# Loads ahead of two stages, finer positions and alternating key and value pages in the output stage of a hybrid decoder step

### What is the reference?

```python
def stick_breaking_block(q, k, v, bias, q_pos, k_pos):
    z = jnp.einsum('bqhd,bkhd->bhqk', q.astype(f32), k.astype(f32)) / math.sqrt(SB_HEAD_DIM)
    z = z + bias.astype(f32)[None, :, None, None]
    mask = k_pos[None, :] < q_pos[:, None]
    log_keep = jnp.where(mask, jax.nn.log_sigmoid(-z), 0.0)
    suffix = lax.cumsum(log_keep, axis=3, reverse=True) - log_keep
    a = jnp.where(mask, jnp.exp(jax.nn.log_sigmoid(z) + suffix), 0.0)
    return jnp.einsum('bhqk,bkhd->bqhd', a, v.astype(f32))
...
    mix = jnp.concatenate([pool_y, sb.reshape(B, L, SB_WIDTH)], axis=-1) * jax.nn.silu(gate.astype(f32))
    y = h + mix.astype(h.dtype) @ w_out
```

### Which lines change?

1. **Loads ahead of C.** A class `Ahead` allocates, before B, the buffers that C reads first: constants, `table`, four of the eight page slots (`pg_held`), and `aT`, `left`, `own`, `xn`, which hold the eight raw weight slices until C overwrites them. B's SP loads the constants behind the store of half 1, the weights behind that of half 2, pages 0 and 2 behind that of half 3; B's POOL loads pages 1 and 3 at the start of pair 2. C's ACT issues no loads any more.
2. **Positions.** Position 0 (key group 0) stands alone. Tiles 0 and 1 have eight positions each, behind an eighth of a projection (`FINE`); tiles 2 to 14 four each.
3. **Alternation.** Key groups 0 to 18 are at positions 0 to 18. Then value groups 0 to 12 (batch 0) at 19, 21, ..., 43 take turns with key groups 19 to 31 (batch 1) at 20, 22, ..., 44. Value groups 13 to 15 follow at 45 to 47, nothing at 48, value groups 16 to 31 at 49 to 64. Tile 2 is positions 17 to 20, tiles 3 to 8 are 21 to 44, tile 9 is 45 to 48, tiles 10 to 13 are 49 to 64, tile 14 has no sample work.
4. **Side work spread.** Splits of the next tile, residual, squares, norm and copies stand between the positions of a tile instead of at its ends; stores and the next x go with them. The sample tile is projected at step 15 and prompt tile 15 last; the sums by token stand inside tile 14.
5. **Loads ahead of F.** `AheadF` holds F's constants, the sample's rows and weight slice 0; E's SP loads them at slot 16 of 32. F's SP loads o and h1 of tile 0 first, then slices 1 to 7; ACT casts slice 0 before it splits o.

```diff
+class Ahead:
...
+        self.GB, self.HELD = 4, 4
+        self.GROUPS = DB // self.GB
+        self.NK = PAST + NS
+        self.aT = sb("aT", [P, self.GROUPS, NPG + 1, P])
+        self.left = sb("left", [P, self.NK + 1])
+        self.own = sb("own", [P, self.GROUPS, W0])
+        self.xn = sb("xn", [P, DM])
...
+    def load_pages(self, eng, io, odd):
+        for n in range(odd, self.HELD, 2):
+            phys = eng.value_load(self.table[0:1, n * NPG:n * NPG + 1], min_val=0, max_val=io["cache_k"].shape[1] - 1)
+            eng.dma_start(self.pg_held[:, n, :], io["cache_k"][0, bass.ds(phys, 1), :, :, :].rearrange(
+                "o p h d -> p (o h d)")).then_inc(self.s_page[n], 16)
...
+    def w_raw(self, k):
+        if k < 4:
+            return self.aT[:, :, :, :].rearrange("p g j i -> p (g j i)")[:, k * DM:(k + 1) * DM]
+        if k < 6:
+            return self.left[:, (k - 4) * DM:(k - 3) * DM]
+        return self.own[:, :, :].rearrange("p g n -> p (g n)") if k == 6 else self.xn[:, :]
...
                         chunk(1, half)
+                    if half == 2:
+                        sp.dma_start(ahead.table[:, :], io["page_table"].rearrange("b n -> (b n)").unsqueeze(0)).then_inc(
+                            ahead.s_table, 16)
+                        load_all(sp, ahead.s_in, ahead.loads)
+                    if half == 3:
+                        for k in range(KC):
+                            sp.dma_start(ahead.w_raw(k), io["w_out_even"][0, k * P:(k + 1) * P, :]).then_inc(ahead.s_w, 16)
+                    if half == 4:
+                        sp.wait_ge(ahead.s_table, 16)
+                        ahead.load_pages(sp, io, 0)
...
                 buf, at = left_of(t, lo)
+                if pr == 2 and t == j == hh == 0:
+                    pool.wait_ge(ahead.s_table, 16)
+                    ahead.load_pages(pool, io, 1)
...
+        FINE = 2
+
+        def subs(j):
+            return 2 if j < FINE else 1
+
+        k_at = {p: p for p in range(NPG + 3)}
+        k_at.update({NPG + 4 + 2 * i: NPG + 3 + i for i in range(NPG - 3)})
+        v_at = {NPG + 3 + 2 * i: i for i in range(NPG - 3)}
+        v_at.update({max(k_at) + 1 + i: NPG - 3 + i for i in range(3)})
+        v_at.update({max(k_at) + 5 + i: NPG + i for i in range(NPG)})
+        last_k = {g: max(p for p in k_at if k_at[p] // NPG == g) for g in range(GROUPS)}
+        ends = max(v_at)
+        order = [("k", k_at[p]) if p in k_at else ("v", v_at[p]) for p in sorted(list(k_at) + list(v_at))]
...
+
+        def scored(p):
+            return k_at.get(p - 1)
...
+            load_x(0)
+            load_x(1)
+            next_group(sp, 0, 0)
+            p = 1
+            for j in range(NT - 1):
+                for i in range(4):
+                    for _ in range(subs(j)):
+                        next_group(sp, p, 0)
+                        p += 1
+                    if i == 0:
+                        sp.wait_ge(s_mlo, 2 * j + 2)
+                        sp.wait_ge(s_mhi, 2 * j + 1)
+                        load_mix(j + 2)
+                    if i == 1 and j >= 2:
+                        store_xT(j - 2)
+                    if i == 1 and j >= 1:
+                        store_h1(j - 1)
+                    if i == 3 and j >= 1:
+                        next_x(j - 1)
+            store_xT(SAMPLE - 2)
+            store_h1(SAMPLE - 1)
+            next_x(SAMPLE - 1)
+            store_xT(SAMPLE - 1)
+            store_h1(SAMPLE)
+            store_xT(SAMPLE)
...
+                if scored(p) is not None:
+                    score(scored(p))
+                if v_group(p) is not None:
+                    sum_values(v_group(p))
...
-                    sample_work(4 * t + i)
-                if t > 0:
-                    turn_xn(t - 1)
-            pe.wait_ge(s_own, GROUPS)
-            for pr in range(H0 // 2):
-                for g in range(GROUPS):
-                    mm = pe.matmul(p_z[:, pr * NS:(pr + 1) * NS], own[:, g, pr * P:(pr + 1) * P],
-                                   to_token[:, g * NS:(g + 1) * NS], start=(g == 0), stop=(g == GROUPS - 1))
-            mm.then_inc(s_tok, 1)
+                    for part in range(subs(j)):
+                        n = KC // 2 // subs(j)
+                        at = KC // 2 * (i % 2) + part * n
+                        project(j, i // 2, range(at, at + n))
+                        sample_work(p)
+                        p += 1
+                    if j == NT - 2 and i == 2:
+                        by_token()
+                if j >= 1:
+                    turn_xn(j - 1)
+            for n in range(2):
+                project(SAMPLE, n, range(KC))
+            turn_xn(SAMPLE - 1)
             for n in range(2):
                 project(NT, n, range(KC))
...
+            def split_w(ks):
+                for k in ks:
+                    act.activation(w_hi[:, k, :], ahead.w_raw(k), ACT.Copy).then_inc(s_whi, 1)
...
+            sample_work(0)
+            act.wait_ge(s_w, 16 * KC)
+            split_w(range(2))
+            m_hi(0, 0)
+            m_hi(0, 1)
+            split_w(range(2, 4))
+            p = 1
+            for j in range(NT - 1):
                 for i in range(4):
-                    sample_work(4 * t + i)
-                if t > 0:
-                    x_out(t - 1)
-                norm(t)
-            m_hi(NT)
-            x_out(NT - 1)
+                    for part in range(subs(j)):
+                        sample_work(p)
+                        if p < 3:
+                            split_w(range(2 * p + 2, 2 * p + 4))
+                        if p == 3:
+                            act.wait_ge(s_wlo, KC)
+                        p += 1
+                    if i == 0 and j >= 2:
+                        x_out(j - 2)
+                    if i == 1 and j >= 1:
+                        squares(j - 1)
+                    if i in (1, 2) and j < NT - 2:
+                        m_hi(j + 1, i - 1)
+                    if i in (2, 3) and j == NT - 2:
+                        m_hi(SAMPLE, i - 2)
+                    if i == 2 and j >= 1:
+                        norm(j - 1)
+            x_out(SAMPLE - 2)
...
                 if real(w + LA) and (w + LA) % SW == SW - 1:
                     gather((w + LA) // SW)
+                if w == NW // 2:
+                    load_all(sp, ahead.s_in, ahead.loads)
...
+        self.loads += [(self.ident[:, :], const("ident")), (self.own[:, :], const("own_batch")),
+                       (self.own_cols[:, :, :], const("own_cols").rearrange("p (b t) -> p b t", t=NS)),
+                       (self.mask[:, :], const("mask_tri_samp", NS, NS)), (self.strict[:, :], const("strict_samp", NS, NS)),
+                       (self.g_o[:, :], io["o_norm"].rearrange("o e -> e o")),
+                       (self.w_first[:, :], io["w_out_odd"][0, 0:P, :])]
+        self.s_in = nc.alloc_semaphore(name="F_loaded")
...
+            return state[:, k, :, :].rearrange("p h d -> p (h d)") if k else ahead.w_first[:, :]
 
...
 
-            for k in range(H1):
+            load(0)
+            for k in range(1, H1):
                 sp.dma_start(w_raw(k), io["w_out_odd"][0, k * P:(k + 1) * P, :]).then_inc(s_w[k], 16)
-                if k == 0:
-                    load(0)
             load(1)
             for b in range(DB):
-                sp.wait_ge(s_wlo, b + 1)
+                if b > 0:
+                    sp.wait_ge(s_wlo, b + 1)
                 sp.dma_start(state[:, b, :, :], io["state_delta"][0, b, :, :, :].rearrange("h k v -> k h v")).then_inc(
                     s_state, 16)
 
...
-            for n in range(4):
-                act.dma_start(src[:, n, :, :], io["strips"][n * H1:(n + 1) * H1, :, SEQ:SEQ + NS].rearrange(
-                    "h p t -> p h t")).then_inc(s_src, 16)
-            load_all(act, s_in, loads)
-
             def o_split(t):
...
 
-            o_split(0)
+            act.wait_ge(s_in, n_in)
             for k in range(H1):
-                act.wait_ge(s_w[k], 16)
+                if k > 0:
+                    act.wait_ge(s_w[k], 16)
+                if k == 1:
+                    o_split(0)
                 act.activation(w_hi[:, k, :], w_raw(k), ACT.Copy).then_inc(s_whi, 1)
...
-    stage_b(nc, io, cat)
-    stage_c(nc, io, cat)
+    with ExitStack() as ctx:
+        ahead = Ahead(nc, io, cat, ctx)
+        stage_b(nc, io, cat, ahead)
+        stage_c(nc, io, cat, ahead)
     with nc.sbuf_tensor("gd", [P, 6, NT + 1, H1], F32) as gd:
         with nc.sbuf_tensor("ba", [2 * H1, SEQ + NS], F32) as ba:
             stage_d(nc, io, cat, ba)
             stage_g(nc, io, cat, ba, gd)
-        stage_e(nc, io, cat, gd)
-        stage_f(nc, io, cat, gd)
+        with ExitStack() as ctx:
+            ahead = AheadF(nc, io, cat, ctx)
+            stage_e(nc, io, cat, gd, ahead)
+            stage_f(nc, io, cat, gd, ahead)
 
 
```

436 lines of the change are left out of this document (213 added, 223 removed).

### What does the profiler show before the change?

How to read it: one execution, slowest core, us unless ns; L and a number is a source line. 1 busy time by engine, 2 the same in 40 slices (tenths; PEclk the granted TensorE clock), 3 DMA queues, 4 the chain that set the end, 5 groups by cost and what they waited for, 6 DMA issues and landing times. The chain is left out here.

```text
span 3273.2 us, 53842 instructions
## 1 busy us (share of the span) xinstructions
PE 2982.2 (91%) x19892; PEld 2614.0 (80%) x19892; DVE 1611.9 (49%) x2528; ACT 1212.3 (37%) x2892; POOL 857.7 (26%) x1223
## 2 busy tenths in 40 slices
PE   7999999889999779989799999999848999995999
PEld 6777899878888667755599999999648999994767
DVE  4562143078888644321455555541037776764251
ACT  5421111189999634322312121211135555552000
POOL 2230000056666511122000000000057766651020
PEclk9999999989999889999799999999959999997999
DMA  4443111173042277798422221222044445435233
GB/s 131 124 140 105 46 40 40 74 168 80 17 91 50 65 229 242 234 315 269 139 79 72 65 78 59 78 79 72 31 109 121 118 120 133 107 94 167 86 119 122
DMA packets 403888, 368.91 MB, mean 113 GB/s; under 512 B 84172, under 2 KB 328081, under 8 KB 398501
## 3 DMA queue, kind: packets, MB, share of 16 engines
q1 hardware_dynamic: 382249, 328.90, 33.9%
q0 software_dynamic: 10240, 33.56, 3.1%
q10 hardware_dynamic: 11168, 3.40, 0.5%
HBM read 251.13 MB, written 114.84 MB: 112 GB/s over the span
## 5 line engine op out<-in xcount | busy, mean ns | idle before, releaser
L1840 PE MATMUL D_ps_y<-D_xT_hi,D_w_hi 128*128 128x416 f32 x1280 | 452.8, 354 | 9.5 <-DVE D_xT_lo L1976 9.5
L1841 PE MATMUL D_ps_y<-D_xT_lo,D_w_hi 128*128 128x416 f32 x1280 | 449.1, 351 | 0.0
L1842 PE MATMUL D_ps_y<-D_xT_hi,D_w_lo 128*128 128x416 f32 x1280 | 448.6, 350 | 0.0
L978 DVE TENSOR_TENSOR_SCAN B_left<-B_ps_z,B_left,B_one 128x512 f32<-128x512 f32 (+3 forms) x272 | 289.7, 1110 | 19.1 <-ACT B_ps_z L939 16.7
L1023 POOL TENSOR_TENSOR B_a<-B_take,B_left 128x512 f32<-128x512 f32 (+3 forms) x272 | 255.8, 958 | 140.6 <-PE B_ps_a L891 82.8
L1840 PEld LDWEIGHTS D_ps_y<-D_xT_hi,D_w_hi 128*128 128x128 f32 x1280 | 240.5, 188 | 12.1 <-issue 9.6
L1842 PEld LDWEIGHTS D_ps_y<-D_xT_hi,D_w_lo 128*128 128x128 f32 x1280 | 240.6, 188 | 3.1
L1841 PEld LDWEIGHTS D_ps_y<-D_xT_lo,D_w_hi 128*128 128x128 f32 x1280 | 241.2, 188 | 2.0
L937 ACT ACTIVATE B_take<-B_ps_z,B_bias 128x512 f32<-128x512 f32 (+3 forms) x320 | 208.5, 652 | 25.5 <-PE B_ps_z L881 18.5
L876 PE MATMUL B_ps_z<-B_qk 128*128 128x128 f32 (+3 forms) x928 | 191.9, 339 | 20.2 <-DVE B_bias L964 19.5
L1640 POOL MEMSET G_ones<- 128x128 f32 x1 | 0.2, 205 | 783.6 <-POOLq L129 783.6
(11 more groups left out here) (404 smaller groups left out, 6876.0 us busy)
## 6 DMA issues: line engine op xcount, KB each, us to landing
scratch_strips<-D_out SPq DMA_DIRECT2D x32, 1040.0 KB, 4.8
scratch_turned<-A_turned SPq DMA_DIRECT2D x64, 256.0 KB, 2.9
C_pg<-in_cache_k POOLq DMA_DIRECT2D x64, 256.0 KB, 4.0
C_pg<-in_cache_k SPq DMA_DIRECT2D x64, 256.0 KB, 3.3
C_pg<-in_cache_v SPq DMA_DIRECT2D x64, 256.0 KB, 4.7
C_pg<-in_cache_v POOLq DMA_DIRECT2D x64, 256.0 KB, 5.3
D_w_raw<-in_w_in_odd SPq DMA_DIRECT2D x32, 512.0 KB, 5.9
B_qk<-scratch_turned SPq DMA_DIRECT2D x30, 384.0 KB, 11.5
```

The costliest lines, as they stand in the source:

```text
L978: dve.tensor_tensor_scan(buf[:, hh, at:at + w][:, ::-1], p_z[n % Z][:, 0:w][:, ::-1], one[:, 0:1].to_broadcast([P, w]), buf[:, hh, at + w: ...
L1840: pe.matmul(dst, w_hi[:, slot, k, :], xT_hi[:, k, cols], start=(k == 0), stop=False)
L1841: pe.matmul(dst, w_hi[:, slot, k, :], xT_lo[:, k, cols], start=False, stop=False)
L1842: mm = pe.matmul(dst, w_lo[:, slot, k, :], xT_hi[:, k, cols], start=False, stop=(k == KC - 1))
```

### How long did it take before?

| | us |
|---|---|
| median of three runs | 3273.0 (3272.97 to 3273.07) |
| the profiled execution | 3274.89 |
| its span in the profile | 3273.2 |
| stage C in it (first load to stage D's first load) | 1126.57 to 1578.29 |
| stage F in it, first load | 2974.23 |

### What happened to the run time?

Run time went down by 1.6%.

The changed kernel takes **3221.3 us** (median of four runs, 3214.33 to 3223.31) against 3273.0 for the kernel before: ratio 0.9838, 95% interval 0.9821 to 0.9855, 51.7 us less, and clear of no change. The prediction was 3222.0 with a range of 3196 to 3243. The profiled execution took 3223.31 us, with a span of 3221.6.

What follows compares the result with a forecast made beforehand. C was taken as bound by loads at its entry, TensorE in keys, transfers in values. Savings of 42.3 us in C and 11.3 in F, less 3 of costs, gave 50.6 off 3274.9; forecast 3222 us, 80% range 3196 to 3243.

Steps and rivals of the forecast that it cites:

- Entry and fine tiles: Start of C: entry 15 us instead of 48.5, tiles 0 and 1 80.7 us with 3 us of page waits.
- Mixed tiles: Tiles 3 to 8 of C: 22.45 us each, 134.7 in all, with 0.6 us wait per key position and transfers hidden.
- Chain of batch 0: Tile 2 of C: 26.4 us, including 3 for the first suffix chain's weights and queued key evictions.
- Chain of batch 1: Around tiles 9 and 10 of C: no chain wait charged; tile 9 was put at 17.5 us.
- Value tiles: Tiles 10 to 13 of C: bound by transfers at 20.7 us a tile, 82.8 in all; tile 9 17.5.
- That is what the alternation is worth: Value part of C: of eight tiles at the transfer-bound pace of 20.7 us, some five remain.
- F: Entry of F: 11.3 us less from early loads, bounds 5 and 15.
- B and E: Costs of the moved loads: B 1 us (bounds 0 and 2.6), E 2 us (bounds 0 and 8).
- against 2: Rival: page lead too short, 1.5 us at 16 fine positions and 1 at 12 mixed key groups; 3255 us, chance 0.12.
- against 4: Rival: the change does not act, loads delay B and E as much as they spare; 3270 us, chance 0.03.
- Covers hold everywhere: Rival: no page or eviction waits, entry of C at 12, value tiles shorter; 17 us less, 3205, chance 0.2.
- rival 3: Slower: mixed traffic in C drops transfers to 0.23 MB per us, fine and mixed tiles 52 us dearer; chance 0.05.

Runs made afterwards that it cites:

- run 0: The changed kernel again, unchanged: 3217.4 us, ratio 0.9836; C 407.3 us in its profile.
- Run 10: Against run 7: low halves also earlier in the fine tiles, and 12 and 42 dummy transposes on TensorE at C's entry; 3185.5 us, ratio 0.9735.
- run 5: The changed kernel with only the first 256 of 512 columns of each value page loaded: one execution, C 396.8 us.
- run 7: The changed kernel with the next tile's low halves made one position earlier on VectorE in tiles 2 to 13: 3197.7 us, ratio 0.9773.
- runs 3: The changed kernel with tile 10's low halves made on VectorE ahead of the third piece of the second chain: 3210.6 us, ratio 0.9821.
- run 2: The changed kernel without alternation, all key groups first and value groups behind them: 3213.5 us, ratio 0.9829.
- run 1: The kernel before with only the early loads of F added: 3257.2 us, ratio 0.9964.
- run 8: The changed kernel with C's early loads issued at C's own start and not in B: one execution, C 423.4 us.
- run 12: The changed kernel with neither early loads nor alternation in C: one execution, C 426.3 us.

### Why was the prediction right, step by step?

C, between marks that the sum and the trace share; the last two columns are the two profiles of the changed kernel. A tile's first-half addition stands behind three quarters of the tile, so the sum is split there:

| stretch of C | sum | after | run 0 |
|---|---|---|---|
| first load to tile 0's first-half addition | 45.3 | 40.8 | 40.8 |
| to tile 3 (rest of the fine tiles, tile 2) | 93.7 | 89.8 | 90.3 |
| to tile 8 (five mixed tiles) | 112.3 | 110.1 | 109.7 |
| to tile 13 (chain of batch 1, value tiles) | 100.7 | 107.6 | 105.1 |
| to tile 14 | 16.0 | 19.8 | 17.5 |
| to D's first load | 41.5 | 43.5 | 43.9 |
| C | 409.4 | 411.5 | 407.3 |

- **Entry and fine tiles**: right, with 15 and 40.35 (half of 80.7) a little too dear. The first projection started 11.3 us after the entry, where the working had 12, and behind it the clock stood at 0.50 up to 1145:

```profile
1140.77 0.80 PE L1315 MATMUL C_ps_y<-C_w_hi,C_mT_hi 128*128 128x512 f32 x1 [4.86 <-DVE C_mT_lo L1575]
```

  Run 10 got 2.0 to 2.5 us back there, where the working charged 3 for the clock. No page came late in the fine tiles (0.4 us in run 0), where 3 us were charged.
- **Mixed tiles**: right. 22.0 a tile for 22.45, held by TensorE (run 5). Evictions cost 0.35 us per key position and not 0.6; 0.7 per tile went to the low halves, which the sum did not have. The two misses offset each other.
- **Chain of batch 0**: the number right, the wait wrong. The sum charged 3 us to tile 2, for the chain's weights and key evictions. What TensorE waited for was the low halves of tile 3, 3.67 us, with a low clock behind; run 7 took the distance from tile 2 to 3 from 23.4 to 17.9.
- **Chain of batch 1**: the step that failed. The sum gave no chain wait to tiles 9 and 10. There the low halves of tile 10 stood behind the chain's piece on VectorE: 3.7 us of wait and a low clock after it, some 6 to 7 us in all (tile 9 to 10 takes 22.7 to 23.1, and 16.3 to 16.4 in runs 3 and 7). The working asked of each wait who is queued behind it for the key evictions, and not for the side work that the change itself had moved to the fourth position.
- **Value tiles**: 20.7 was too dear; tiles 11 to 13 are 19.2 to 20.5 apart, and 18.0 to 20.0 were seen in run 2. The they came from were one draw (82.2 us for four tiles, 77.1 in run 1 with the same code).
- **"That is what the alternation is worth"**: wrong. Three tiles fewer at the transfers' pace was true, but what that saves (at most 2 to 3 us each, what run 5 gained with half pages) most likely went to the waits for low halves and key evictions that the mixed tiles have and value tiles don't. Without turns the kernel is no slower (run 2). The total was right because the early loads (12 to 16, run 8) and the rest of the change in C (21 to 25, run 12) carried it.
- **The total of C**: in part luck. Against the first profile, the first three stretches of the table were 10.6 us too dear and the last three 12.7 too cheap, so 2.1 were left of them.
- **End**: 2 us more than the sum. The sample tile's wait is gone as foreseen.
- **F**: 13.6 for 11.3, inside its bounds. The casts end 16.4 us after the first load, for the 16.4 of the sum, and tile 0's first addition comes 11.3 earlier (23.9 after the first load, 35.2 before); the 2.3 above appear behind it, 1.1 in the next tile. They most likely come from TensorE, whose first projection now runs beside the casts (first matmul at 2947.15, 5.5 before they end). That overlap was named as the reason of the upper bound.
- **B and E**: 3 us were charged, nothing is seen. C's first load stands 2.95 us later than before, but 2.45 of it are there when B starts, in stage A, whose code is untouched; B is 0.5 longer in this pair of profiles and 0.8 shorter than in run 1, which has none of C's loads. For a dearer E spoke a rule of the Trainium skill, "DMA: Bandwidth & Descriptors", section Specifications (pieces below 512 bytes are read, modified and written). The 128-byte pieces left no mark on E here (598.3 us on average over thirteen profiles with them, 598.5 before).

Of the rivals, none happened as a whole: pages were in time but for a few us (against 2), TensorE kept its pace with 301 GB/s beside it (against 3), and every load that was moved paid (against 4). "Covers hold everywhere" was true of nearly all but VectorE's queue. The 52 us that rival 3 adds are 49: it counts a fine tile from 38.85 and not from the 40.35 of the sum.

### What carries over to other kernels?

When side work of the next tile is spread into the gaps of this one, look up in each in-order queue what it stands behind: a piece that needs nothing must not stand behind one that waits for another engine. One instruction pair a position earlier was worth 20 us of C here, more than the alternation of page streams that looked like the idea of the change. And before a change with several parts is explained by its most visible one, take that part out alone.
